# Output weights awaited in three groups and contracted in their order of arrival; the convolution's last columns stored when they are made

### Which function is being tuned?

```
p = h @ w_in
A = latent attention of p        (512 wide: the prompt causal, the samples against paged caches)
B = RWKV-7 time mixing of p      (256 wide, carries a state S and the last projected row)
C = gate * conv3(C * u)          (256 wide; its last two input columns are an output)
h = LN(alpha*h + concat(A, B, C) @ w_out)
h = LN(alpha*h + top-2 of 32 SwiGLU experts, routed in groups)
```

### What was edited?

w_out gets three semaphores in the place of one, for the groups (0, 2, 4, 5), (3, 6, 7) and (1,). The products contract in the order 0, 2, 4, 5, 3, 6, 7, 1, and TensorE waits for a group ahead of its first slice, in the first half of the first row tile of a layer. The store of the convolution's last columns gets a semaphore of its own, cvp_out. It is issued when VectorE has marked "conv", ahead of the wait for st1 and y. Slice 1 is loaded directly behind slices 3, 6 and 7 and waits for cvp_out alone. The stores of the state and of the last row follow it. What waited for them through st_out at 96 now stands ahead of the load of o_mixT for the second row tile (n == 1), at 80.

```diff
+OUT_GROUPS = ((0, 2, 4, 5), (3, 6, 7), (1,))
+OUT_K = sum(OUT_GROUPS, ())
+OUT_PLACE = {k: g for g, places in enumerate(OUT_GROUPS) for k in places}
...
                 for k in (0, 2, 4, 5):
                     load_w_out(l, k)
+                sp.wait_ge(dve_a.sem, dve_a.at(("a", l, NPT - 1), "conv"))
+                sp.dma_start(o["cv_p"][l], cvp[:, :, P:P + LEAD]).then_inc(cvp_out, 16)
                 sp.wait_ge(pe_a.sem, pe_a.at(("a", l, NPT - 1), "st1"))
                 sp.wait_ge(dve_a.sem, dve_a.at(("a", l, NPT - 1), "y"))
                 for k in (3, 6, 7):
                     load_w_out(l, k)
+                sp.wait_ge(cvp_out, 16 * (l + 1))
+                load_w_out(l, 1)
                 sp.dma_start(o["wkv_p"][l], ST[:].rearrange("p f v -> p (f v)")).then_inc(st_out, 16)
                 sp.dma_start(o["sh_p"][l], carry[:, 8:16]).then_inc(st_out, 16)
-                sp.dma_start(o["cv_p"][l], cvp[:, :, P:P + LEAD]).then_inc(st_out, 16)
-                sp.wait_ge(st_out, 96 * (l + 1))
-                load_w_out(l, 1)
 
             def load_w_out(l, k):
-                sp.dma_start(w_out[:, k, :], a["w_out"][l][:, D * k:D * k + D]).then_inc(w_out_s, 16)
+                sp.dma_start(w_out[:, k, :], a["w_out"][l][:, D * k:D * k + D]).then_inc(w_out_s[OUT_PLACE[k]], 16)
...
+                    if n == 1:
+                        sp.wait_ge(st_out, 80 * (l + 1))
                     if n:
                         sp.dma_start(o_mixT[u][:], mixd[i]).then_inc(mixT_in[u], 16)
...
+                    if n == q == 0 and OUT_K[k] in (group[0] for group in OUT_GROUPS):
+                        g = OUT_PLACE[OUT_K[k]]
+                        pe.wait_ge(w_out_s[g], 16 * len(OUT_GROUPS[g]) * (l + 1))
                     if r == 0:
                         if n == 0:
-                            pe.wait_ge(w_out_s, 128 * (l + 1))
                             pe.wait_ge(dve_a.sem, dve_a.at(("a", l, NPT - 1), "y"))
...
-                    m = mm(K[q], o_mixT[u][:, k * P:k * P + P], w_out[:, k, 512 * q:512 * q + 512], k == 0, k == 7)
+                    f = OUT_K[k]
+                    m = mm(K[q], o_mixT[u][:, f * P:f * P + P], w_out[:, f, 512 * q:512 * q + 512], k == 0, k == 7)
```

More of the change, by code:

```diff
@@ L325, in build @@
         ckv_in, kr_in = [sem(f"ckv_in{u}") for u in four], [sem(f"kr_in{u}") for u in range(2)]
-        rcst_in, w_out_s, ln1_in, mixT_in, hx_in, x_out = sem("rcst_in"), sem("w_out_s"), sem("ln1_in"), [sem(f"mixT_in{u}") for u in three], [sem(f"hx_in{u}") for u in three], sem("x_out")
+        rcst_in, cvp_out, w_out_s, ln1_in, mixT_in, hx_in, x_out = sem("rcst_in"), sem("cvp_out"), [sem(f"w_out_s{g}") for g in three], sem("ln1_in"), [sem(f"mixT_in{u}") for u in three], [sem(f"hx_in{u}") for u in three], sem("x_out")
         xb_in, yb_out = [sem("xb_in0"), sem("xb_in1")], sem("yb_out")
@@ L461, in load_layer @@
                     sp.wait_ge(dve_a.sem, dve_a.at(("a", l - 1, NPT - 1), "yn"))
-                    sp.wait_ge(st_out, 96 * l)
+                    sp.wait_ge(st_out, 80 * l)
                     sp.wait_ge(act_s.sem, act_s.at(("sfin", l - 1), "a"))
@@ L688, in _ @@
             sp.wait_ge(rows_out, 32 * TILES * L)
-            sp.wait_ge(st_out, 96 * L)
+            sp.wait_ge(st_out, 80 * L)
+            sp.wait_ge(cvp_out, 16 * L)
         @block.gpsimd
@@ L2709, in s @@
                     if self.b == 0 and g == 0:
-                        dve.wait_ge(st_out, 96 * self.l + 48)
+                        dve.wait_ge(st_out, 80 * self.l + 48)
                     dve.tensor_tensor_reduce(pS[g % 2], Q[0], window[:, 0:512], 1.0, LOW, ALU.add, ALU.max, smg[:, g, 0:1])\
```

### What does the profiler show before the change?

The page is one execution under the profiler, slowest core; times in us unless marked ns, Lnnn a source line. Parts: engine busy times, 40 slices in busy tenths (PEclk is TensorE's granted clock), DMA queues, the critical chain, the costliest instruction groups (busy, mean ns, idle before and its releaser), DMA issues.

```text
span 3099.3 us, 56741 instructions
## 1 busy us (share of the span) xinstructions
PE 2731.8 (88%) x22522; PEld 1529.7 (49%) x22522; DVE 1425.9 (46%) x3976; ACT 791.2 (26%) x1875; POOL 653.5 (21%) x651
## 2 busy tenths in 40 slices
PE   6999899999989959999599978999999897799980
PEld 3445566666655533333244446666666454233320
DVE  3212677666653452222442056667665435322227
ACT  0101255455532101111110024545555210011110
POOL 1000111111100035555310011111111000555534
PEclk9998899999999979999799969999999998899995
DMA  7113242322232439997651132323322326599956
GB/s 281 72 38 99 62 128 92 92 92 92 92 111 102 195 133 362 362 362 279 258 185 49 40 103 83 121 92 109 93 92 88 121 75 249 205 361 350 354 194 223
DMA packets 171843, 503.08 MB, mean 162 GB/s; under 512 B 48412, under 2 KB 89376, under 8 KB 146368
## 3 DMA queue, kind: packets, MB, share of 16 engines
q1 hardware_dynamic: 101760, 307.91, 28.7%
q0 software_dynamic: 50240, 120.23, 11.2%
q10 hardware_dynamic: 19584, 71.31, 5.8%
HBM read 629.93 MB, written 86.89 MB: 231 GB/s over the span
## 4 chain that ended last, share of the span: by engine, by line
PE 75%; DVE 10%; DMA 7%; ACT 3%; DVEq 2%; issue 2%; SPq 0%; POOL 0%; ACTq 0%; POOLq 0%
PE ps L831 68%; PE ps L828 7%; DMA xs<-pd 2%; DMA c_x<-xd 1%; DVE grams L2216 1%; DVE S_all L2680 1%; DMA w_in<-in_w_in 1%; ACT PT L1682 1%; ACT kT L1682 1%; DMA c_b<-ybd,dga 1%; DVE c_x L2252 1%; DMA ybd<-yb 0%; DMA out_cv_p<-grams 0%; ACT S_all L1942 0%; DVEq L2681 0%
## 5 line engine op out<-in xcount | busy, mean ns | idle before, releaser
L831 PE MATMUL ps<-w_slots,xbT 128*64 128x512 f32 (+1 forms) x2048 | 457.5, 599 | 18.5 <-DVE xbT L3161 18.5
L831 PE MATMUL ps<-hT,w_in 128*128 128x512 f32 x896 | 386.3, 592 | 1.2 <-ACT hT L1682 1.2
L758 POOL DMA_INDIRECT xb<-xd,idall x256 | 256.1, 1000 | 152.8 <-issue 80.4
L831 PEld LDWEIGHTS ps<-w_slots,xbT 128*64 128x64 f32 x2048 | 143.7, 138 | 286.7 <-issue 267.7
L831 PE MATMUL ps<-w_out,o_mixT 128*128 128x512 f32 x576 | 261.8, 601 | 22.0 <-DMA w_out<-in_w_out 20.7
L831 PEld LDWEIGHTS ps<-hT,w_in 128*128 128x128 f32 x896 | 169.6, 190 | 211.3 <-issue 208.6
L831 PE MATMUL ps<-w_slots,hidT 128*64 128x512 f32 (+1 forms) x1024 | 234.3, 597 | 10.0 <-issue 8.7
L3161 DVE STREAM_TRANSPOSE xbT<-xb 128x1024 f32<-128x1024 f32 x64 | 79.7, 1245 | 351.8 <-DMA xb<-xd,idall 344.3
L831 PE MATMUL ps<-grams 64*64 64x64 f32 (+1 forms) x4624 | 174.7, 222 | 29.2 <-DVE grams L2216 21.6
L831 PEld LDWEIGHTS ps<-grams 64*64 64x64 f32 (+1 forms) x4624 | 154.4, 136 | 56.7 <-issue 28.0
L1682 ACT ACTIVATE kT<-ps 128x512 f32<-128x512 f32 x256 | 138.9, 593 | 147.9 <-PE ps L828 147.4
(11 more groups left out here) (399 smaller groups left out, 4287.3 us busy)
## 6 DMA issues: line engine op xcount, KB each, us to landing
w_slots<-in_w_gu SPq DMA_DIRECT2D x64, 2048.0 KB, 12.5
w_slots<-in_w_dn SPq DMA_DIRECT2D x64, 1024.0 KB, 6.8
ybd<-yb ACTq DMA_DIRECT2D x64, 512.0 KB
pd<-stage SPq DMA_DIRECT2D x56, 256.0 KB, 2.4
out_y<-c_h ACTq DMA_DIRECT2D x27, 512.0 KB, 2.7
w_in<-in_w_in SPq DMA_DIRECT2D x6, 2048.0 KB, 28.3
o_mixT<-mixd SPq DMA_DIRECT2D x18, 512.0 KB, 4.1
o_h<-out_y SPq DMA_DIRECT2D x18, 512.0 KB, 5.0
```

The costliest lines, as they stand in the source:

```text
L758: pool.indirect_dma_start(xb[p % 2][:, 256 * q:256 * q + 256], None, x_quarters, bass.IndirectOffsetOnAxis(ap=idall[:, NE * q + p:NE * q + ...
L831: return pe.matmul(out, lhsT, rhs, start=start, stop=stop, skip_group_check=True)
```

### What were the times without the change?

| | us |
|---|---|
| median of three executions | 3108.15 |
| lowest, highest | 3090.97, 3110.42 |
| profiled execution | 3101.45 |
| its span | 3099.3 |
| TensorE busy (matmul) | 2731.8 (88%) |
| VectorE busy | 1425.9 (46%) |
| ScalarE busy | 791.2 (26%) |
| GpSimd busy | 653.5 (21%) |
| mean granted clock of TensorE | 0.94 of full |

### What did the forecast say?

TensorE, with 75% of the chain, was taken as the bound, pausing once a layer for w_out. Gains of 10.0 and 11.5 us gave 21.5 us off the four executions' average of 3102.7: 3081 us, range 3066 to 3096.

### What happened to the run time?

Faster: a run takes 0.83% less time than it did.

Seven executions of the changed kernel had a median of 3073.94 us (3063.74 to 3093.3), beside 3107.87 us for the kernel before, executed in turn with it. One of the seven before took 4162.5 us; the median counts it in, the ratio leaves it out and sets the mean of the seven after, 3075.5 us, against the mean of the other six before, 3101.3 us. The ratio is 0.9917 with a 95% interval of 0.9896 to 0.9938, that is 26 us less (19 to 32). A second series of the same pair gave 0.9934 (0.9912 to 0.9956), 20.5 us less (14 to 27). The forecast was 3081 us, from a gain of 21.5 us.

A forecast was written before the change was run, and what follows sets the result against it.

The forecast's parts named there:

- The pause: TensorE's idle time ahead of the first product with w_out, 10.09 us and 10.65 us, would go in both layers.
- what is late next: VectorE's negm for head 0's scores, done at 907.85 in layer 0, would hold the scores of head 1.
- the sum: Scores of head 1 start 10.0 us earlier in layer 0; layer 1 gains 11.5 us; together 21.5 us less.
- The new gap: TensorE would idle 1.6 us ahead of the scores of head 1, from 906.3 to 907.9, until negm.
- the prediction's list of signs: Expected traces: pause gone, 1.6 us gap ahead of head 1's scores at clock 1.00, columns' store landing under 7 us.
- The transfers: Ahead of the products: columns' store lands in 4 us, slice 1 in 7.7 us, with 3.4 us in hand.
- the 2.4 us that it gave o_h: The load of o_h behind mixC's store moves earlier too; its result is ready 2.4 us before TensorE needs it.
- The rival on the clock: The clock falls in the gap ahead of head 1's scores, losing up to 3.4 us a layer: 3087; chance 0.12.
- Given back later: Late slice 1 or o_h, or the expert stage, absorbs part of the lead; about 3091 if half; chance 0.1.

The follow-up runs named there:

- one gap filled: The changed kernel with two more products with w_out moved ahead of the scores of head 1; ratio to the kernel before 0.9916.
- groups and order alone: The kernel before with only the three semaphores and the new order, the columns' store and slice 1's load left as before; ratio to before 0.9932.
- both gaps filled: The changed kernel with four products ahead of head 1's scores and two more, from head 0, ahead of the last sample product; ratio to the kernel before 0.9913.
- the single wait: The changed kernel with all three waits for w_out put ahead of TensorE's first product; ratio to the kernel before 0.9953.
- the plain order: The changed kernel with the products contracting in the order 0 to 7; ratio to the kernel before 0.9967.
- slice 1 late: The changed kernel with slice 1's load moved behind the store of mixC on SyncE's queue; ratio to the kernel before 0.9949.

### Why was the prediction right?

**The pause and what is late next.** Both held within 0.15 us: the sum took 10.0 and 11.5 us, the distances show 9.91 and 11.36. The step that decided it was to look for the next limit before claiming everything. The idle time (10.09 + 10.65 us) and the slow rows behind it (4.0 us, beside the same rows at full clock) would have promised 24.8 us. The new gap takes 3.4 us of it, which the kernel with one gap filled then got back. The idle time alone, 20.7 us, would have come near the measured 21.3 by luck, since the two things that it leaves out nearly cancel. VectorE's negm at 4.38 us behind the last sample product's start was read from the kernel before, since nothing in its list hung on w_out; after, it is at 4.38 us again (914.14 - 909.76). The gap ahead of the scores was 1.45 us in layer 0, as the prediction's list of signs has it. In layer 1 that sign and full clock there failed: no gap, and the granted clock at 0.51 in the last sample product (see the rival below). The gain was the same.

**The transfers.** Between 2.5 and 7.2 us I took 4 us for the columns' store; it took 3.7 to 4.4. Slice 1 was given 7.7 us and took 6.8 and 6.1, so 4.4 us were in hand and not 3.4. By an estimate from the fit of the Trainium skill ("DMA: Bandwidth & Descriptors", in "Anatomy of one DMA", the row of the fixed cost) slice 1 would have landed 6.8 us behind the first of the four issues; it landed 8.1 us behind it in layer 0 (916.7 - 908.59) and 7.4 us in layer 1. The measurement decides, and the estimate was short by 0.6 to 1.3 us; the page gives the fit as one of the GpSimd path, while these loads are SyncE's. It did not matter, with 4.4 us in hand. o_h's first use moved with the rest: it was 28.7 us behind the last sample product's start (932.19 - 903.47) and is 18.9 us behind it (928.68 - 909.76).

**What the prediction did not see.** It costed the early store as the step that lets slice 1 come early, and never asked what the order alone would do. Its own numbers held the answer: today slice 1 lands 910.76 + 3.84 = 914.60, and the new order first needs it 11.3 us behind 903.47, at 914.8. The early store is worth 1.1 us here; it buys margin, not time. The sum was right because it took the edits together; which of them earns the time, it had not worked out. It also left the smallest reserve out of its list. The load of o_mixT for the second row tile, issued at 922.79, took 7.1 us and is needed two products after 929.99, at 931.7: 1.8 us in hand, and 1.7 us in layer 1, less than the 2.4 us that it gave o_h. With both gaps filled just this load came late.

**The rival on the clock** was half right, and its price wrong. It named the new gap, ahead of the scores; no profile shows the clock fall there. The clock fell in the old gap, ahead of the last sample product, in layer 1 of both profiles of the changed kernel and in layer 0 of neither. It cost nothing there, because the slow stretch was over when negm came: the last sample product lost 0.85 us and the two products behind it 0.87 us, which used up the new gap and no more. Layer 0 at full clock and layer 1 with the slow stretch have the same distance of 12.18 us. I had let the slow stretch last through the scores and two products.

**Given back later.** By the changed kernel nothing was. From head 0's transposes to the first expert's product it takes 213.4 to 214.3 us in both kernels and both layers, and the end takes 89 us. What differs is the expert stage of layer 1. It took 355.8 us in the kernel before and 367.1 us in this profile of the changed one, but 358.6 us in the second profile of the very same kernel, and 353.1 us with groups and order alone, which has the same order of work there. In all profiles but that one it lies between 353.1 and 358.6 us, so the 11.3 us belong to this one execution and not to the change. The windows of the changed kernel and of groups and order alone (length, busy time and count of PE, PEld, DVE, ACT, POOL, PEclk, DMA share, GB/s):

```profile
2635.20:3002.30 367.10, 355.13 (x1600) 122.37 (x1600) 84.14 (x126) 39.66 (x95) 185.46 (x186) 0.98 0.82 300
```

```profile
2629.10:2982.20 353.10, 349.71 (x1600) 118.51 (x1600) 83.55 (x126) 39.68 (x95) 185.37 (x186) 0.99 0.85 311
```

It is the same number of matmuls, yet TensorE is busy 5.4 us longer in the first, at a lower mean clock, and idle 8.6 us longer. One place where it was lost is a pause of 4.66 us ahead of one expert's second product group, with matmuls of 1061 ns behind it in the place of 592:

```profile
2857.66 6.23 PE L838 MATMUL ps<-w_slots,hidT 128*64 128x512 f32 x16 [4.66 <-issue]
```

The profile puts that pause down to "issue"; whether it is a weight transfer that came late, as the 1.44 us of "issue" were above for the single wait, was not tested and stays open. The range had to be 30 us wide for this reason. Whether a series would move by over 1%, which had a chance of 0.27, hung on scatter and not on the mechanism: the first moved by 0.83%, the second by 0.66%. The first median lies 7 us under the forecast, within that scatter as well.

### What carries over to other kernels?

When an engine waits for several transfers at once, ask at which of its operations each is first needed, and put the late one last in any order that is free. Ten microseconds of transfer were hidden here without becoming shorter, while making the transfer earlier without splitting the wait gave only half of that. Before a pause is counted as a gain, read how far the other engines stand at its start: the next limit was in the old trace, to the tenth of a microsecond. And follow a local gain to the end of the stage: the last kernel's lead at one row was gone at the next stage.

### What did the runs show of the hardware?

**The same gap drops the clock or does not.** TensorE idles 1.61 to 1.62 us ahead of the last sample product in all kernels but the last. The windows in the changed kernel: in layer 0 the 8.64 us that end with that product, all at full clock (PEclk 1.00), and in layer 1 that product alone, at about half (0.51):

```profile
902.20:910.84 8.64, 6.80 (x125) 4.36 (x120) 6.98 (x25) 2.00 (x6) 0.00 (x0) 1.00 0.16 33
```

```profile
2408.79:2410.65 1.86, 1.86 (x32) 1.38 (x32) 1.53 (x5) 0.00 (x0) 0.00 (x0) 0.51 0.89 304
```

In 16 such gaps (eight profiles, two layers each) the last sample product ran slow (1.67 to 1.94 us in the place of 1.08) four times: in layer 1 of both profiles of the changed kernel, in layer 1 of the plain order, and in layer 0 with slice 1 late. Half clock is 1.2 GHz. The order of TensorE's work ahead of the gap is the same each time. With the gap filled (the last kernel) the stretch stayed at full clock in both layers.

```profile
902.80:905.70 2.90, 2.88 (x36) 1.48 (x36) 2.54 (x7) 0.00 (x0) 0.00 (x0) 1.00 0.62 182
2398.40:2401.30 2.90, 2.81 (x36) 1.49 (x36) 2.50 (x7) 0.07 (x1) 0.00 (x0) 1.00 0.64 181
```

Two layers are too few to say that filling it is what kept the clock.

**A gap of 0.64 us can do it too.** Further on, TensorE waits 0.64 us for VectorE's o_h, in both layers of all nine profiles. In 16 of these 18 gaps the eight matmuls behind it take 3.70 us, in two (layer 0 of the last kernel, layer 1 of the plain order) 5.40 us, which is 1.7 us lost. The row of the kernel with one gap filled, then that of the last kernel:

```profile
940.73 3.70 PE L838 MATMUL ps<-w_out,o_mixT 128*128 128x512 f32 x8 [0.64 <-DVE o_h L2989]
```

```profile
938.86 5.40 PE L838 MATMUL ps<-w_out,o_mixT 128*128 128x512 f32 x8 [0.64 <-DVE o_h L2993]
```

In the last kernel TensorE had been busy for all of the ten microseconds up to 938.0, at a granted clock of 1.00; in the 4 us behind the gap the granted clock is 0.57. From head 0's transposes on, all kernels have the same order of work, so the order by itself doesn't explain which of the gaps the clock fell in.
